# Handing one dense layer to the next without closing the program stage, in a four-layer transformer kernel

### Which function is being tuned?

```python
# first block, two layers
y = jnp.concatenate([y_conv, y_diff, y_delta], axis=-1) @ w_out[l]   # y_diff, y_delta: normed per head; y_conv: layer norm, silu
x = x + rms_norm(y, post_mix_w[l])
h = rms_norm(x, pre_mlp_w[l])
y = jnp.square(jax.nn.relu(h @ w_ff1[l])) @ w_ff2[l]                 # 1024 -> 4096 -> 1024
# even layer
y = ((y - ym) * lax.rsqrt(yv + RWKV_GN_EPS)).reshape(bsz, t, B_WIDTH)
y = y * gn_g + gn_b                                                  # group norm of each 64-wide head
y = (y + bonus) * g                                                  # then an output projection, and a gated
                                                                     # (silu) feed-forward, 1024 -> 2816 -> 1024
```

### What does the change do?

1. `linear` becomes a class `Dense` whose engine programs are functions, and `run_dense` writes the programs of several layers behind one another in **one phase**. `feed_forward` gives it all four layers. The semaphores' starting values for all four are set at the phase's start (`preset_scalar`, `preset_vector`).
2. Where a layer has one `ahead` of it in the phase, waits replace the barrier: PE's first unit waits for each hidden tile (`gated_low`) and for each bank; ACT waits for the next weights and for the last product of the slot before it rounds; the low part of slot 0 that the `Primer` makes signals the next layer directly. One round of such a layer is written out ahead of its loop.
3. `mixer_norms` and `group_norm` become `MixerNorms` and `GroupNormFirst`, streams of the output projection behind them. Both slots of weights are rounded within the norms, each tile of `y` is rounded when it is done, and the first two units stream. The mixer's tiles come in the order six head tiles, two conv tiles; the group norm's in their own order, of which the first four are done before the phase. Fillers: 6 and then 4 in place of 6, 14 and 5 (mixer); 10 ahead of the spreading in place of 26 and 12 behind it (group norm).

```diff
+    with phase(nc, *[f"{name}_{n}" for n, layer in enumerate(layers) for name in layer.names]) as (block, *sems):
...
+        @block.tensor
+        def _(pe):
+            for layer in layers:
+                layer.on_tensor(pe)
...
             def multiply(i, s):
                 pe.wait_ge(low_ready[s], i + 1)
                 for j in range(tiles):
                     b = s * tiles + j
-                    pe.wait_ge(free_bank(s, j), i + 1)
+                    pe.wait_ge(self.free_bank(s, j), i + 1)
+                    if ahead is not None and type(i) is int and i == 0 and b < ahead.n_banks:
+                        slot, tile = divmod(b, ahead.n_banks // SLOTS)
+                        pe.wait_ge(ahead.free_bank(slot, tile), 1 + ahead.of_slot[slot])
                     for k in range(kt):
+                        if ahead is not None and ahead.n_gates and b == 0 and type(i) is int and i == 0:
+                            pe.wait_ge(ahead.gated_low[k % ahead.n_gates], k // ahead.n_gates + 2)
...
             def round_weights(i, s):
+                if ahead is not None and type(i) is int and i == 0:
+                    act.wait_ge(ahead.loaded[s], 16)
+                    act.wait_ge(*ahead.last_product(s))
...
+class NormsFirst:
...
+        self.order = [(k, s) for k in tiles[:both] for s in range(SLOTS)]
+        self.order += [(k, s) for s in range(SLOTS) for k in tiles[both:]]
...
+    def round_weights(self, act):
+        n = self.weights.size
+        for s in range(SLOTS):
+            act.wait_ge(self.ring_loaded[s], 16)
+            self.nc.scalar.activation(self.mem.w_high[:, s, 0:n], self.mem.ring[:, s, 0:n], ACT.Copy) \
+                .then_inc(self.weights_high, 1)
...
+class GroupNormFirst(NormsFirst):
...
+    def round_parts(self, act, second_weights):
+        nc, per = self.nc, 2 * TT
+        for k in range(A_GROUPS):
+            self.round_part(k)
+        for i in range(RW_PAIRS):
+            act.wait_ge(self.centred, i + 1)
+            nc.scalar.activation(self.squares[:, i, :], self.y[:, A_GROUPS + i, :], ACT.Square).then_inc(self.squared, 1)
+        self.round_weights(act)
+        act.wait_ge(self.summed, 1)
+        nc.scalar.activation(self.root[:, :, :, :].rearrange("p i t h -> p (i t h)"), self.sums[:, 0:RW_PAIRS * per],
+                             ACT.Sqrt, bias=self.mem.eps[:, 2:3], scale=1.0 / HEAD).then_inc(self.rooted, 1)
+        for i in range(RW_PAIRS):
+            act.wait_ge(self.gated, i + 1)
+            self.round_part(A_GROUPS + i)
```

More of the change, by code:

```diff
@@ L406 @@
 LOADED, SPLIT = 1, 2
[L409 to L439, removed]
@@ L457, in linear @@
         primer = Primer(nc, mem, following, primer_sems)
-        of_slot = [len(range(s, units, SLOTS)) for s in range(SLOTS)]
+        self.low_ready, self.product, self.taken, self.loaded = low_ready, product, taken, primer.loaded
+        self.gate_ready, self.gate_scaled, self.gated_low = gate_ready, gate_scaled, gated_low
         loops = max(units - SLOTS, 0) // SLOTS
@@ L510, in _ @@
                 lead.load(sp)
+            if stream is not None:
+                stream.load(sp)
             if not primed:
@@ L518, in _, with on_tensor @@
                 primer.loads_done(sp)
-        @block.tensor
-        def _(pe):
+        def on_tensor(pe):
             high, low = parts
[L524 to L528, removed]
             def multiply_streaming():
@@ L620, in take @@
                                          ACT.Silu if gate == "silu" else ACT.Relu).then_inc(gate_ready[s * per + g], 1)
+                if ahead is not None and gates and type(i) is int and i == 0 and s == 0:
+                    act.wait_ge(*ahead.last_product((ahead.of[2].units - 1) % SLOTS))
                 for g, (from_tile, to_tile) in enumerate(gates):
@@ L641, in square_added @@
                     square(i * n_banks + b, added.target[:, i * n_banks + b, :])
-            if gates:
-                for g in range(n_gates):
-                    act.sem_inc(gate_ready[g], 1)
-            elif not on_vector:
-                for b in range(n_banks):
-                    act.sem_inc(taken[b], 1)
             def round_following(s):
@@ L837, in __init__ @@
         self.total = mem.bank[len(mem.bank) - 2]
-        self.fillers = 14 if branch is not None else 5
+        self.fillers, self.splits, self.tiles = 14 if branch is not None else 5, False, list(range(KD))
         self.sum_behind = 2 * (KD - 1) - 1 if branch is None else None
@@ new lines, in feed_forward @@
+    n_work = n_gates + 1 if with_branch else n_gates + SLOTS
+    with parts_of(nc, KD) as parts, parts_of(nc, ff.part) as hidden, \
+            buffers(nc, factor=[P, SEQ], work=[P, n_work, SEQ]) as (factor, work):
+        gated, scaled = work[:, 0:n_gates, :], work[:, n_gates:, :]
+        branch = None
+        if with_branch:
+            branch = Branch(nc, mem, mem.h, branch_gain, mem.bank[7], work[:, n_gates, :], mem.x)
+            scaled = work[:, 0:SLOTS, :]
+        stream = StreamFirst(nc, mem, mem.x, gain, parts, factor, power, mem.h, branch)
+        layers, primed = [], SPLIT if with_branch else LOADED
+        for half in range(2):
+            layers.append(Dense(nc, mem, ff.up[half], parts, gate=ff.gate, result=hidden, primed=primed,
+                                following=ff.down[half], stream=None if half else stream,
+                                gate_scale=factor if by_token else None, ahead=layers[-1] if layers else None))
+            primed = SPLIT if layers[-1].split_following else LOADED
@@ L1178, in feed_forward @@
             adds = half or by_token
-            with buffers(nc, scaled=[P, SLOTS, SEQ], sq=[P, 3, SEQ]) as (scaled, sq):
-                primed = linear(nc, mem, ff.down[half], hidden, None if adds else scaled_out(nc, out, factor),
+            layers.append(Dense(nc, mem, ff.down[half], hidden, None if adds else scaled_out(nc, out, factor),
                                 on_vector=True, primed=primed, following=following if half else ff.up[1],
-                                split=not half,
-                                added=AddScaled(out, factor, scaled) if adds else None,
-                                sums=SquareSums(mem, sq) if half and summed else None)
+                                split=not half, added=AddScaled(out, factor, scaled) if adds else None,
+                                sums=SquareSums(mem, work[:, SLOTS:, :]) if half and summed else None,
+                                ahead=layers[-1], factor_ready=lambda: stream.factor_ready))
```

606 lines of the change are left out of this document (371 added, 235 removed).

### Where does the old version spend its time?

One profiled execution on the slowest core, in us unless ns is written; L12 is line 12 of the kernel. 1 busy time (PEld: TensorE's weight loads), 2 busy tenths in 40 slices (PEclk: granted clock), 3 DMA queues, 4 the chain that ended last, 5 costly groups with the idle time before them and its releaser, 6 DMA issues. The chain is left out here.

```text
span 4097.9 us, 53445 instructions
## 1 busy us (share of the span) xinstructions
PE 3791.1 (93%) x20865; PEld 3204.8 (78%) x20865; DVE 1594.2 (39%) x2749; ACT 1294.8 (32%) x2317; POOL 394.9 (10%) x281
## 2 busy tenths in 40 slices
PE   8999999999999999999997898999999869999998
PEld 7777877777867887777785776777776649999997
DVE  3475535342457453523347544333435420000001
ACT  3374534232356543413223322222213311111111
POOL 0251002001044000200100001000001000000000
PEclk9999999999998999999997889999999789999999
DMA  3100012222200001222220002222230026666663
GB/s 142 36 1 1 0 60 74 92 82 94 89 16 1 1 0 62 83 86 99 83 72 16 1 32 73 85 98 79 103 114 1 21 105 210 226 221 223 222 232 132
DMA packets 64066, 344.96 MB, mean 84 GB/s; under 512 B 9116, under 2 KB 15132, under 8 KB 33452
## 3 DMA queue, kind: packets, MB, share of 16 engines
q1 hardware_dynamic: 59020, 330.65, 22.6%
q0 software_dynamic: 4896, 12.27, 1.5%
HBM read 328.33 MB, written 13.50 MB: 83 GB/s over the span
## 5 line engine op out<-in xcount | busy, mean ns | idle before, releaser
L559 PE MATMUL bank<-high 128*128 128x512 f32 x2384 | 940.3, 394 | 51.4 <-DVEq L747 24.8
L560 PE MATMUL bank<-low,high 128*128 128x512 f32 x2384 | 936.4, 393 | 0.0
L561 PE MATMUL bank<-high,low 128*128 128x512 f32 x2384 | 936.4, 393 | 0.0
L559 PEld LDWEIGHTS bank<-high 128*128 128x128 f32 x2384 | 453.3, 190 | 153.6 <-DVE low L692 28.1
L560 PEld LDWEIGHTS bank<-low,high 128*128 128x128 f32 x2384 | 453.2, 190 | 95.5 <-issue 1.0
L561 PEld LDWEIGHTS bank<-high,low 128*128 128x128 f32 x2384 | 452.7, 190 | 94.7
L609 ACT ACTIVATE high<-weight_ring 128x2048 fp32r<-128x2048 f32 (+1 forms) x149 | 276.6, 1859 | 714.0 <-PE bank L561 625.8
L3668 PE MATMUL bank<-chosen,glu_ring 128*128 128x176 f32 x2816 | 427.0, 314 | 2.7 <-ACT chosen L3732 2.7
L3668 PEld LDWEIGHTS bank<-chosen,glu_ring 128*128 128x128 f32 x2816 | 422.9, 191 | 4.8 <-issue 4.8
L692 DVE TENSOR_TENSOR low<-weight_ring,high 128x2048 fp32r<-128x2048 f32 (+1 forms) x149 | 333.9, 2243 | 191.7 <-ACT high L609 191.7
L239 PE MATMUL bank<-filler 128*128 128x512 f32 x695 | 238.5, 477 | 50.0 <-PEq L172 44.0
(11 more groups left out here) (555 smaller groups left out, 4701.4 us busy)
## 6 DMA issues: line engine op xcount, KB each, us to landing
glu_ring<-in_w_expert SPq DMA_DIRECT2D x88, 1024.0 KB, 6.8
weight_ring<-in_w_ff SPq DMA_DIRECT2D x64, 1024.0 KB, 4.9
down_ring<-in_w_expert_down SPq DMA_DIRECT2D x64, 704.0 KB, 5.1
weight_ring<-in_w_in SPq DMA_DIRECT2D x22, 1024.0 KB, 4.8
weight_ring<-in_w_ffe SPq DMA_DIRECT2D x22, 1024.0 KB, 4.9
weight_ring<-in_w_downe SPq DMA_DIRECT2D x16, 704.0 KB, 4.0
weight_ring<-in_w_ino SPq DMA_DIRECT2D x11, 1024.0 KB, 5.0
weight_ring<-in_w_ine SPq DMA_DIRECT2D x9, 1024.0 KB, 4.8
```

The costliest lines, as they stand in the source:

```text
L559: nc.tensor.matmul(mem.bank[b][:, :], whole, high[:, k, :], start=(k == 0), stop=False)
L560: nc.tensor.matmul(mem.bank[b][:, :], whole, low[:, k, :], start=False, stop=False)
L561: last = nc.tensor.matmul(mem.bank[b][:, :], rest, high[:, k, :], start=False, stop=(k == kt - 1))
```

### How fast was the old version?

| | |
|---|---|
| median of 3 runs | 4075.86 us (4065.80 to 4081.03) |
| the profiled execution | 4099.68 us, of which span 4097.9 us |
| PE busy / weight loads busy | 3791.1 us (93%) / 3204.8 us (78%) |
| DVE / ACT / POOL busy | 1594.2 (39%) / 1294.8 (32%) / 394.9 us (10%) |
| mean granted clock of PE | 0.938 of full speed |

### Faster or slower?

The kernel now needs 1.3% less time.

| | before | after |
|---|---|---|
| median | 4078.45 us of 4 runs | 4019.20 us of 4 runs (4013.58 to 4035.20) |
| ratio of the runs | | 0.9869, 95% interval 0.9843 to 0.9895 |
| the profiled execution | 4099.68 us | 4035.20 us, span 4032.9 us |
| PE busy, mean granted clock | 3791.1 us, 0.938 | 3756.3 us, 0.940 |

The change made the kernel 1.3% faster, 59 us by the medians; forecast were 4018 us. Both profiled executions lie above their kernel's median, so terms are compared stage by stage. A mixer or group-norm stage is counted here from the norms' first product (`bank<-y,const_cols` in TensorE's timeline) to the last product of the output projection, a feed-forward from there to its own last product; "first" is the time from the stage's start to its first dense product.

What follows compares the result with a forecast made beforehand. TensorE is busy 93% of the span, so gains lie in its idle time and clock. 31.8 + 8.2 + 9.4 + 10.5 − 2.0 = 57.9 us, 1.41%, takes the 4075.86 us median to 4018 us; range 4004 to 4040.

Steps and rivals of the forecast that it cites:

- Part 1: Six handovers between first-block feed-forward layers: 21.7 us idle and 10.1 us of low clock go, 31.8 us together.
- The cover: First-block handovers: hidden tiles ready 2.8 and slot 1's weights 6.3 us after the last product, needed after 9.5 and 10.9.
- Part 2: Even feed-forward: 4.8 us from down to up, 3.4 us from up to down where the weights' wait stays; 8.2 us.
- Part 3: Two mixer norms with output projection: first product 5.0 us earlier, less a 0.3 us wait, twice; 9.4 us, bounds 3 and 10.
- 2 x: Mixer norms: the gain of 5.0 less 0.3 us was counted alike for both mixers, 9.4 us.
- The new streaming wait: Mixers' output projection: the two streamed units end 5.4 us apart, engine work between takes 5.7; wait 0.3 us, bounds 0 and 1.91.
- Part 4: Group norm: root about 3 us later, first product 8.3 to 9.8 us earlier, 1.6 us low clock gone; 10.5 us, bounds 5 and 13.4.
- Costs: Three feed-forwards: setting and clearing four layers' semaphores costs each between nothing and 1.85 us, taken as 0.7; 2.0 us in all.
- no handover in the first block is left: Rival, first-block handovers only halved: late weights or hidden tiles replace the barrier; gain 42 us, 4034 us; chance 0.10.
- the norms give their gain: Against the rival that mixer and group norms give nothing, streaming waiting for low parts: gain 38 us, 4038 us; chance 0.08.
- the even layer's low clock does not end sooner: Against the rival that it does and the group norm's weights cost nothing: 5 to 6 us more, 4012 us; chance 0.05.
- the clock holds across the handovers: Against the slower rival, clock cut within the unbroken feed-forward products: 156 us at low clock gives 4097 us; chance 0.02.

### Why was the prediction right, and where it was off?

- **Bound and place.** Right: idle time and clock at the handovers and norms were the gain; 56.9 of the profiled pair's 65.0 us lie in these stages.
- **Part 1, handovers in the first block: 31.8 us.** From the first streamed to the last product the two feed-forwards lose 19.2 and 16.1 us. The first is 2.7 us too good by its clock: behind the stream's two waits (1.8 us within it, 1.9 at its end) the clock was low in both stages before and in the second after, but 1.00 behind the second wait in the first one after (1.6 us there, 1.1 within the stream). This comes and goes in kernels with the same code here, and no run shows what decides it. Like for like it is 16.5 + 16.1 = 32.7 us. The cover came out within 0.1 us.
- **Part 2, even layer: 8.2 us.** Measured 7.8 from first to last product. The waits left were forecast at 4.5 and are 4.37 us. That the low clock behind them was left as it is fits: 2.5 us each.
- **Part 3, mixers: 9.4 us.** Measured 6.4. The step that failed is "2 x": all rows came from the first mixer. The second stage of the profile before was 3.2 us shorter, its sums having run at a higher clock. Like for like the term is 2 x 4.8 = 9.6 us. The new streaming wait, forecast at 0.3, shows as 0.4 us more from first to last product (43.78 to 44.15).
- **Part 4, group norm: 10.5 us.** Measured 10.95, with each step near its forecast. But 1.6 of it is the clock that the prediction has go with the wait, and the old norms showed the same wait without it: that reason failed, and the agreement is luck by this much. Without it the term is 9.3 us measured, where 8.9 were forecast.
- **Costs: 2.0 us.** This term was mis-sized. The starts of the feed-forwards lost 1.72 + 1.64 + 0.27 us. At the ends, the waits at the barrier behind them grew from 0.86 to 1.52 us in the first block and by 0.6 in the even layer, some 1.9 us: 5.5 in all. The wait before, now and with the feed-forward back in four phases:

```profile
1019.06 5.49 PE L239 MATMUL bank<-filler 128*128 128x512 f32 x15 [0.86 <-PEq L172]
```
```profile
997.05 6.06 PE L239 MATMUL bank<-filler 128*128 128x512 f32 x15 [1.52 <-PEq L172]
```
```profile
2017.47 5.46 PE L239 MATMUL bank<-filler 128*128 128x512 f32 x15 [0.85 <-PEq L172]
```

  So the longer wait belongs to the one phase; that it is the clearing of four layers' semaphores was argued, not tested alone. Starting values (0.5) and this wait (0.6) were in the bounds. The table load of 1.28 us in two feed-forwards was not in the sum, as a call that had gone with its branch of the code was overlooked.
- **The sum.** Like for like 32.7 + 7.8 + 9.6 + 10.95 - 5.5 = 55.5 us, where 57.9 were forecast; without part 4's 1.6 us of clock it is 53.9 against 56.3. The two comparisons of medians give 59.3 and 50.5 us. The forecast's closeness to 4019.20 is therefore partly luck within this scatter.
- **Rivals.** None came true: no handover in the first block is left, the norms give their gain, the even layer's low clock does not end sooner, and the clock holds across the handovers.

### What carries over to other kernels?

Count a phase's end as wait plus clock: here some 3.6 us of idle time (21.7 / 6) and 1.7 us lost to low clock behind it, and look for which of the next layer's inputs can be ready before it. Compare stages, not totals, where a change is worth about 1%, and read a price from each stage that it is used for: the same code had two lengths 3.2 us apart. When code is moved to another branch, list every instruction that the old branch issued, also the ones whose result nobody reads.

### What was not expected of the hardware?

- Behind a gap of 2.6 us and four 128x512 products, 48 small products (128x2) of the mixers' norms took 10.24 us in some stages and 7.13 us in others, in one program and one execution; with eight 128x512 fillers ahead they took 8.01 and 5.42 us. The granted clock over them was 0.50, 0.74, 0.65 and 1.00, in this order.
- After a wait of some 2 us, the same first products of the old group norm's dense layer ran at a granted clock of 0.52 in one execution and 1.00 in another.
- ScalarE loads a table ahead of a logarithm and again ahead of the exponential that follows it, 1.28 us each (627.29 and 629.29 above). The Trainium skill (*ScalarE: Activation LUTs*, "Table sets: the hidden batching unit") counts one load for this pair, as one set holds both functions; the rows here do not agree, and show two.
